# A one-core decoder step with split weights: state panels, casts and folds of the mixers in another order

### What is the reference?

```python
h = h + 0.5 * gt1 * swiglu(modulate(h, norm_ffn1, sh1, sc1), w_ffn1_up, w_ffn1_down)
xm = modulate(h, norm_mix, shm, scm)
qkv_a, z, b, a, q_b, k_b, v_b, gate_a, gate_b = split_cols(xm @ w_in, ...)
# A: gated DeltaNet, 8 heads, with a state of 128x128 for each head and sample
S = S * exp(g);  delta = beta * (v - k @ S);  S = S + outer(k, delta);  o_a = q @ S
# B: dilated window attention, 3 groups of 4 heads; samples read three caches
merged = sigmoid(gate_a) * (o_a @ w_proj_a) + sigmoid(gate_b) * (o_b @ w_proj_b)
h = h + gtm * (merged @ w_out)
h = h + 0.5 * gt2 * swiglu(modulate(h, norm_ffn2, sh2, sc2), w_ffn2_up, w_ffn2_down)
y = rmsnorm(h)
```

### What was edited?

The four state panels are loaded one gate panel earlier, and the split of the gate panel behind them moves behind two copies. The sample state's store and the load that reuses its buffer are issued for the same piece. The squares of the mixer-A output come before the split of the second attention panel. One cache panel each moves from steps 11, 12 and 13 to the step behind, so that the last is read in step 14, and both last value folds follow it there. In the last mixer-A step ScalarE waits for the panel before it writes `bhi`; VectorE splits the low part of the second mixer-B panel before the gate product, and `blo` comes after both. The low part of the first output panel is split inside step 6 of mixer B.

```diff
--- before.py
+++ after.py
@@ -158,7 +158,7 @@
 R_N1 = R_QKV + 2
 R1 = R_N1 + 2 + CT + 4 * (G_DWA - G_QKV) - S_BA
 G_LATE = 2 * KD - 8
-R_STATE = S_GATE + G_LATE + 2 + R1
+R_STATE = S_GATE + G_LATE + 1 + R1
 R2 = R1 + N_STATE
 R3 = R2 + 4 * S
 R_OUT = S_OUT + R3 + N_CACHE
@@ -167,7 +167,7 @@
 NT_BUF = 6
 O_BANK = (0, 1, 3)
 HI_AT, LO_AT = (0, 1, 3, 4), (0, 1, 2, 4)
-CACHE_AT = (2, 3, 4, 5, 6, 7, 11, 11, 12, 12, 13, 13)
+CACHE_AT = (2, 3, 4, 5, 6, 7, 11, 12, 12, 13, 13, 14)
 A_FF1 = BANKS
 A_FF_HALF = UP + KD
 A_QKV = A_FF1 + 2 * A_FF_HALF
@@ -230,7 +230,7 @@
 
 def r_gate(q):
 
-    return At(S_GATE + q + (R1 if q < G_LATE + 2 else R2))
+    return At(S_GATE + q + (R1 if q < G_LATE + 1 else R2))
 
 
 def r_ff2(o):
@@ -647,7 +647,7 @@
             for k in range(H):
                 load(At(R1 + S_Z + k), t["win"][W_Z + k])
             for q in range(2 * KD):
-                if q == G_LATE + 2:
+                if q == G_LATE + 1:
                     for k in range(N_STATE):
                         load(At(R_STATE + k), t["state"][k])
                 load(r_gate(q), t["wgate"][q])
@@ -723,13 +723,12 @@
             pool.wait_ge(sample_o, 1)
             pool.dma_start(rot[:, :], t["rot"]).then_inc(rot_loaded, 16)
             for c in range(HB // HG):
-                b = c % NT_BUF
+                b, turn = c % NT_BUF, c // NT_BUF
                 pool.wait_ge(outer_used, c + 1)
                 pool.dma_start(columns(t["delta_s"], c), tbuf[b][:, :, :]).then_inc(state_stored[b], 16)
-                if 1 <= c <= HB // HG - NT_BUF:
-                    b, turn = (c - 1) % NT_BUF, (c - 1) // NT_BUF
+                if c + NT_BUF < HB // HG:
                     pool.wait_ge(state_stored[b], 16 * (turn + 1))
-                    pool.dma_start(tbuf[b][:, :, :], columns(t["state"], c - 1 + NT_BUF)).then_inc(state_loaded[b], 16)
+                    pool.dma_start(tbuf[b][:, :, :], columns(t["state"], c + NT_BUF)).then_inc(state_loaded[b], 16)
             for sl in range(S):
                 pool.wait_ge(rope_ready, 2 * G * (sl + 1))
                 pool.dma_start(t["k"].rearrange("p (g s) n -> p g s n", s=S)[:, :, sl, :], ks[:, :, :])\
@@ -991,9 +990,9 @@
                 split_hi(At(S_GATE + q), r_gate(q) if q < 2 * KD else r_dwa(q - 2 * KD))
 
             take_gate(G_LATE - 1)
-            late_hi(G_LATE + 1)
             wide_copy(wide, 0)
             wide_copy(wide, 1)
+            late_hi(G_LATE + 1)
             wide_copy(wide, 2)
             late_hi(G_LATE + 2)
             take_gate(G_LATE)
@@ -1006,8 +1005,6 @@
                 late_hi(q)
                 take_gate(q - 2)
 
-            split_hi(At(S_DWA + 1), r_dwa(1))
-            take_gate(2 * KD - 1)
             act.wait_ge(sample_o, 1)
             act.wait_ge(outer_used, HB // HG)
             for k in range(4, NT_BUF):
@@ -1015,6 +1012,8 @@
             for c in range(2):
                 act.activation(osq[:, 4 * c:4 * c + 4, :], oT[:, 4 * c:4 * c + 4, :], ACT.Square)\
                    .then_inc(o_squares, 1)
+            split_hi(At(S_DWA + 1), r_dwa(1))
+            take_gate(2 * KD - 1)
 
             def ahead(p):
 
@@ -1100,10 +1099,10 @@
                 copy_probs(sl)
 
             for k in range(KD):
+                done(At(S_PA + k))
                 if k == KD - 1:
                     act.wait_ge(mixed, 1)
                     act.activation(bhi[:, :, :], oB[:, :, :], ACT.Copy).then_inc(mix_hi, 1)
-                done(At(S_PA + k))
                 for j in range(N_CACHE):
                     if CACHE_AT[j] == k:
                         wide_copy(awide, N_STATE + j)
@@ -1667,25 +1666,18 @@
                                 sa[:, 1, :].rearrange("p (b h) -> p b h", b=NS),
                                 mp[:, 2, 0:SB].rearrange("p (b h) -> p b h", b=NS), ALU.add).then_inc(mixed, 1)
 
-            def mix_low():
-                dve.wait_ge(mixed, 1)
-                dve.wait_ge(mix_hi, 1)
-                v.tensor_tensor(blo[:, :, :], oB[:, :, :], bhi[:, :, :].bitcast(F32), ALU.subtract).then_inc(mix_lo, 1)
-
             for k in range(KD):
                 a = At(A_PA + k)
+                if k == KD - 1:
+                    mix()
                 if k + 2 < KD:
                     split_lo(At(S_PA + k + 2), r_proj(k + 2), W_A)
-                if k == KD - 1:
-                    mix_low()
+                else:
+                    split_lo(At(S_PB + k + 2 - KD), r_pb(k + 2 - KD), W_B)
                 done(At(S_PA + k))
                 b = slice(a.slot(BANKS), a.slot(BANKS) + 1)
                 v.tensor_tensor(gates(2 * k), acc[:, b, 0:NT], gates(2 * k), ALU.mult)\
                  .then_inc(acc_taken[a.slot(BANKS)], 1)
-                if k == KD - 2:
-                    mix()
-                if k + 2 >= KD:
-                    split_lo(At(S_PB + k + 2 - KD), r_pb(k + 2 - KD), W_B)
                 if k == 8:
                     dve.wait_ge(srow_ready, 1)
                     v.tensor_copy(sL[0:SB, 0:G * P], mp[0:SB, 1, 0:G * P])
@@ -1704,6 +1696,9 @@
 
             own_taken(A_PA + KD - 1)
             dve.sem_inc(acc_taken[(A_PB - 1) % BANKS], 1)
+            dve.wait_ge(mixed, 1)
+            dve.wait_ge(mix_hi, 1)
+            v.tensor_tensor(blo[:, :, :], oB[:, :, :], bhi[:, :, :].bitcast(F32), ALU.subtract).then_inc(mix_lo, 1)
 
             def merge_lo(k):
                 dve.wait_ge(merged_ready, k + 1)
@@ -1725,6 +1720,8 @@
                     merge_lo(k - 1)
                 if k + 2 < KD // 2:
                     split_lo(At(S_PB + k + 2), r_pb(k + 2), W_B)
+                elif k + 2 == KD // 2:
+                    split_lo(At(S_OUT), At(R_OUT))
                 if k:
                     dve.wait_ge(merged_lo, k)
                 for w in range(2):
@@ -1732,8 +1729,7 @@
                     ins = v.tensor_tensor(mgd[:, 2 + w, :], mgd[:, w, :], both_gates[:, q + 2 * w, :], ALU.add)
                 ins.then_inc(merged_ready, 1)
             merge_lo(KD // 2 - 1)
-            for k in range(2):
-                split_lo(At(S_OUT + k), At(R_OUT + k))
+            split_lo(At(S_OUT + 1), At(R_OUT + 1))
             set_gate(GTM, 1.0, (GTM + KD) // 4)
             dve.wait_ge(h_loaded, 16)
             for body, rounds, p, r, g in stretches(OUT_PLAN):
@@ -2279,8 +2275,8 @@
                             key_fold(j - 1)
                         if j > N_CACHE // 2:
                             value_fold(j - 1)
-                if k == KD - 2:
-                    value_fold(N_CACHE - 1)
+                        if j == N_CACHE - 1:
+                            value_fold(j)
                 if k == 8:
                     key_fold(N_CACHE // 2 - 1)
                     for g in range(G):
```

### Where does the old version spend its time?

How to read it: one execution, slowest core, us unless ns; L and a number is a source line. 1 busy time by engine, 2 the same in 40 slices (tenths; PEclk the granted TensorE clock), 3 DMA queues, 4 the chain that set the end, 5 groups by cost and what they waited for, 6 DMA issues and landing times.

```text
span 2845.8 us, 51903 instructions
## 1 busy us (share of the span) xinstructions
PE 2753.5 (97%) x21861; PEld 2551.9 (90%) x21861; DVE 1388.1 (49%) x1714; ACT 1049.2 (37%) x1066; POOL 29.7 (1%) x64
## 2 busy tenths in 40 slices
PE   5799999999999999999999999999999999999998
PEld 2499989999999898899987999989799999999997
DVE  0444445444444665656546555464544445444454
ACT  1333333333334432534333444343433333333332
POOL 0000000000000000000001000000000000000000
PEclk9799999999999999999999999999999999999999
DMA  9766665666665677423356566666665445555453
GB/s 382 282 245 233 251 224 182 222 250 229 235 230 169 241 282 281 167 104 105 118 209 221 212 231 232 240 256 230 244 245 232 177 157 183 194 182 182 151 173 122
DMA packets 93649, 605.11 MB, mean 213 GB/s; under 512 B 10560, under 2 KB 10688, under 8 KB 35152
## 3 DMA queue, kind: packets, MB, share of 16 engines
q1 hardware_dynamic: 88720, 582.06, 55.6%
q0 software_dynamic: 4368, 19.94, 2.0%
q10 hardware_dynamic: 432, 1.21, 0.1%
HBM read 590.55 MB, written 12.62 MB: 212 GB/s over the span
## 4 chain that ended last, share of the span: by engine, by line
PE 89%; DMA 4%; DVE 3%; ACT 3%; issue 1%; DVEq 0%; ACTq 0%; SPq 0%
PE acc L1780 24%; PE acc L1781 23%; PE acc L1788 23%; PE mp L1853 4%; PE acc L2010 2%; PE acc L2011 2%; PE acc L2016 2%; ACT whi L754 2%; DMA raw<-in_ada 2%; DVE wlo L1159 1%; DMA raw<-in_win 1%; DMA raw<-in_up 1%; PE mp L2084 1%; PE mp L2076 1%; PE mp L1880 1%
## 5 line engine op out<-in xcount | busy, mean ns | idle before, releaser
L1159 DVE TENSOR_TENSOR wlo<-raw,whi 128x2048 fp32r<-128x2048 f32 (+2 forms) x445 | 929.8, 2090 | 847.9 <-ACT whi L754 847.7
L1780 PE MATMUL acc<-xhi,whi 128*128 128x264 f32 x4064 | 1024.0, 289 | 7.1 <-ACT whi L754 7.1
L1781 PE MATMUL acc<-xlo,whi 128*128 128x264 f32 x4064 | 1008.8, 286 | 0.0
L754 ACT ACTIVATE whi<-raw 128x2048 fp32r<-128x2048 f32 (+2 forms) x445 | 777.7, 1748 | 573.2 <-PE acc L1788 401.0
L1780 PEld LDWEIGHTS acc<-xhi,whi 128*128 128x128 f32 x4064 | 769.7, 189 | 85.1 <-issue 77.8
L1781 PEld LDWEIGHTS acc<-xlo,whi 128*128 128x128 f32 x4064 | 771.0, 190 | 0.3
L1788 PE MATMUL acc<-xhi,wlo 128*128 128x264 f32 x4064 | 531.8, 284 | 0.0
L1788 PEld LDWEIGHTS acc<-xhi,wlo 128*128 128x128 f32 x4064 | 506.4, 188 | 0.0
L1780 PE MATMUL acc<-uhi,whi 128*128 128x264 f32 x1408 | 355.2, 289 | 5.0 <-DVE ulo L1293 5.0
L1781 PE MATMUL acc<-ulo,whi 128*128 128x264 f32 x1408 | 348.9, 284 | 0.0
L1780 PEld LDWEIGHTS acc<-uhi,whi 128*128 128x128 f32 x1408 | 265.8, 189 | 6.6 <-DVE ulo L1293 5.6
(11 more groups left out here) (332 smaller groups left out, 1872.6 us busy)
## 6 DMA issues: line engine op xcount, KB each, us to landing
raw<-in_up SPq DMA_DIRECT2D x176, 1024.0 KB, 4.9
raw<-in_ada SPq DMA_DIRECT2D x144, 1024.0 KB, 6.5
raw<-in_down SPq DMA_DIRECT2D x128, 704.0 KB, 4.1
raw<-in_win SPq DMA_DIRECT2D x69, 1024.0 KB, 6.5
raw<-in_wgate SPq DMA_DIRECT2D x32, 1024.0 KB, 4.8
raw<-in_wout SPq DMA_DIRECT2D x16, 1024.0 KB, 5.9
raw<-in_wproj SPq DMA_DIRECT2D x24, 512.0 KB, 4.8
raw<-in_cache SPq DMA_DIRECT2D x12, 1024.0 KB, 5.3
```

Of the source, the lines that this page charges most:

```text
L754: act.activation(whi[:, s.slot(SPLIT), 0:width], raw[:, r.slot(RAW), 0:width], ACT.Copy)\
L1159: v.tensor_tensor(wlo[:, s.slot(SPLIT), 0:width], raw[:, r.slot(RAW), 0:width], whi[:, s.slot(SPLIT), 0:width].bitcast(F32), ALU.subtract)\
L1780: mm(dst, w, xh, start=starts and k == 0, stop=False)
L1781: mm(dst, w, xl, start=False, stop=False)
```

### How fast was the old version?

| quantity | value |
|---|---|
| median of 3 runs | 2850.09 us (2847.77 to 2854.04) |
| the profiled execution's own time | 2847.77 us |
| span of the profile | 2845.8 us |
| PE busy | 2753.5 us (97%) |
| PEld busy | 2551.9 us (90%) |
| DVE busy | 1388.1 us (49%) |
| ACT busy | 1049.2 us (37%) |
| mean DMA rate | 213 GB/s |

### What was expected?

TensorE was taken to bound the whole kernel (busy 2753.5 of 2845.8 us). Terms of +4.9, +1.6, about +0.5 and 0 to 1 us were summed to +7: 2850.1 + 7 = 2857 us, range 2852.5 to 2861.

### Did it help?

Run time went up by 1.0%.

The changed kernel takes 2880.31 us (median of 4 runs, 2877.10 to 2880.62); the kernel before, beside it, 2848.93 us. The ratio is 1.0103, with a 95% interval of 1.0088 to 1.0118: 31 us slower, where 7 us were forecast.

A forecast was written before the change was run, and what follows sets the result against it.

The forecast's parts named there:

- the square, the store order and the cache places: Squares, sample-state store order and moved cache reads: taken as covered by busy TensorE, with nothing added to the sum.
- The end of mixer A: Before mixer B's first panel: bhi, whi, wlo, gate product, blo in one chain, about 5.4 us against 0.54: +4.9 us.
- The first output panel's wlo: Where mixer B ends: with wlo ahead of the seventh merge, the wlo pass starts near 1909.4, not 1907.8: +1.6 us.
- The state panels: In the gate stage: the later gate panel behind the state panels costs 0 to 1 us.
- The doubled value fold and the cache places: Behind the last cache panel the fold waits for its own copy, about +0.5 us; cache places covered by busy TensorE.

### Why the prediction missed

It gave 2857 us, 7 us more than before, with a range of 2852.5 to 2861; the time was 2880.3, 31 us more than before. The direction was right and the size was not. The stages below are stretches of TensorE's work in one profile each.

**The main cause.** Almost half of the 31 us comes from GpSimd's order of stores and loads for the sample state, together with the squares that now stand ahead of a panel split. With GpSimd's order alone put back in the changed kernel it took 2864.98 us, 15.3 less; with those two edits alone in the kernel before, 2864.76, 15.6 more. GpSimd now waits for the store it has just issued, 3.4 to 6.0 us, before it issues the load and may go on to the next store. So one piece takes 5.5 us where it took 3.18, VectorE waits 16.1 us for pieces, and the last stores go out late. ScalarE waits for two of them with the squares, the next attention panel's whi waits behind the squares, and TensorE idles 5.6 us there, beside 4.2 us among the outer products. The granted clock falls behind these waits, from 1.00 to 0.66 in stretches of 5 us.

**The step that failed for it.** The prediction said that the square, the store order and the cache places are covered by busy TensorE. It put the three at nothing and read no row of GpSimd's queue for it. The squares by themselves are covered: in the changed kernel with GpSimd's old order TensorE does not wait there. From the products of the sample state to the sum of squares TensorE took 86.1 us before and 105.4 in the changed kernel. In the kernel before with GpSimd's order alone that stage took 2.3 us more; with the order and the squares' new place, 11.2 us more. The profile before held the warning: GpSimd waited up to 6.1 us for a store's end and the stores took 5.6 us (median) to land, while VectorE used up a piece each 3.18 us. Two rows of the kernel before, of its timeline and of its DMA issues:

```profile
1524.36 0.54 POOL L732 DMA_DIRECT2D tbuf<-in_state  x1 [6.11 <-DMA out_delta_s<-tbuf]
```

```profile
out_delta_s<-tbuf POOLq DMA_DIRECT2D x16, 256.0 KB, 5.6
```

With stores that take that long, a single one under way does not keep that pace.

The Trainium skill, "DMA: Bandwidth & Descriptors", section "Anatomy of one DMA — SWDGE (gpsimd) path", gives for a transfer issued from GpSimd about 2.0 us plus its bytes at the full rate, by which a 256 KB store would take about 2.6 us, an estimate. With the 0.8 us that the trace shows from a store's landing to the next issue, a turn would take some 3.4 us, an estimate too, and the serial order would nearly have kept the pace of 3.18. These stores took 3.6 to 6.5 us in the chain of waits, with 1 MB panel loads under way in the same stretch; the measurement decides.

**The slower clock was left out.** Every term of the sum counted a wait at its length. The runs show a second cost behind it. With the new end of mixer A alone, TensorE waited 5.2 us where it had waited 0.5, and the granted clock of the next 5 us was 0.54 and of the 5 us behind them 0.78: 4.7 us of waiting and 2.4 us of slower matmuls in mixer B, 7.1 us more in the medians (2856.28). In the whole change TensorE's idle time grew by 19.9 us and its busy time by 13.8 us from the sample state's products on. At the lower of the two levels (1.2 GHz) consecutive matmuls of 264 columns started 0.22 us apart, against 0.12 us at 2.4 GHz. The Trainium skill, "TensorE: Matmul & The Clock Gate", section "Wait — 56ns, not 53.3ns?", gives columns over 1.2 GHz when cold and columns over 2.4 GHz plus 2.5 ns when warm. For 264 columns that is an estimate of 0.220 and 0.1125 us; the trace agrees with the first and lies about 0.007 above the second.

**The end of mixer A: right in its chain and its wait.** The prediction put bhi, whi, wlo, gate product and blo in one chain behind the last panel, about 5.4 us. The trace shows that chain, and a wait of 5.23 us. Mis-sized was what it costs: +4.9 us forecast, +7.1 measured with this part alone, the rest being the slower clock.

**The first output panel's wlo: right in its chain.** The last xlo was forecast 8.8 us behind the start of that panel's whi, and ended 8.73 us behind it. The wait grew as forecast (2.9 us for xlo, in place of 1.4 for wlo), +1.6 forecast; but the stage behind mixer B's start grew by 4.1 us with this part and the cache reads alone, with a granted clock of 0.77 behind the waits. Some 1.4 of the 4.1 us lie over 400 us further on and are not shown to belong to it.

**The state panels: taken too low.** 0 to 1 us was forecast for the gate panel that is now loaded behind them. Alone it costs 5.4 us (2855.05 against 2849.66): TensorE waits 2.8 us for its whi, which waits for its load, and the granted clock falls to 0.72 for 5 us. In the program its slot comes free only when the first state panel has been read.

**The doubled value fold and the cache places: wrong wait.** The fold (the sum over a cache panel's products) was forecast to wait 0.5 us for its own copy, and the new cache places to be covered. In the changed kernel the last two folds ran as one with no wait; the wait, 1.6 us where it was 0.5, came at an earlier fold, whose copy stands on ScalarE behind a whi that waits for a weight panel. With cache reads and output panel's wlo alone the stage of the value caches grew by 2.4 us and the kernel by 7.9 (2857.53).

**What stays open.** The parts' medians add to 36.0 us and the change costs 31.4; the intervals are too wide to say that they overlap. In the stage of the sample state it is the other way: 11.2 us for GpSimd's order with the squares and 4.5 for the state panels, 15.7 together, against 19.3 in the change; why is not shown. The cache reads and the output panel's wlo were not timed apart. The squares' new place alone was not timed in the kernel before; that it costs nothing there is read from the changed kernel.

### What carries over to other kernels?

Where a queue stores a buffer and then refills it, compare one turn (the store's whole time to landing and the load's issue) with the pace at which buffers are used up; if it is longer, let the wait be for an older store, so that two are under way: here a piece took 3.18 us so and 5.5 us with one, with six buffers either way. Before an instruction is moved behind a wait on an in-order engine, ask what else of that engine then stands behind the same wait, and try the edits of one path together: here one that showed no wait and one that cost its stage 2.3 us made 11.2. Where TensorE is busy all the time, look for the granted clock behind a new wait of a few microseconds: here such waits cost about one and a half times their length (4.7 us and 2.4 behind it at the end of mixer A; 2.8 us in 4.5 for the gate panel; 12.4 and 6.9 in the stage of the sample state).

### What was not expected of the hardware?

Short waits were followed by a lower granted clock too, but not all of them. Behind a wait of 2.8 us it was 0.72 in one 5 us stretch, and in the kernel with the moved cache reads, whose wait there was 1.1 us, 0.71. In the kernel with GpSimd's order and the squares' new place it was 0.78 from 1885 to 1890 us, behind no wait longer than 0.5 us. With GpSimd's order alone, single waits of up to 1.7 us among the sample state's outer products left it at 1.00 there, and so did the kernel before with 1.4 us in front of the output panel's wlo pass. The length of a single wait does not tell the two apart in these runs. Some 800 us behind the only edited lines of the kernel with GpSimd's order alone, from 2315 to 2320 us, the clock was 0.79; in the kernel before it was 1.00 there.

Stores of the same 256 KB from GpSimd took from 3.6 to 6.5 us in one stretch of 60 us.
